# Samples' attention of a hybrid decoder step: probabilities turned ahead of the next scores, key copies on two engines

### What does this kernel compute?

```python
kg = gather(kb, ii).reshape(B, NSA_KV_HEADS, qbs, n_top * SLC_BLOCK, HEAD_DIM)
vg = gather(vb, ii).reshape(B, NSA_KV_HEADS, qbs, n_top * SLC_BLOCK, HEAD_DIM)
...
sc = jnp.einsum('bqgnd,bgqsd->bqgns', qb, kg) * scale
pr = masked_softmax(sc, mask)
return jnp.einsum('bqgns,bgqsd->bqgnd', pr.astype(vg.dtype), vg)
...
s = jnp.einsum('btgnd,bsgd->btgns', qg, k) * (HEAD_DIM ** -0.5)      # window_dense
p = masked_softmax(s, mask[None, :, None, None, :])
return jnp.einsum('btgns,bsgd->btgnd', p.astype(v.dtype), v)
...
o = (o_cmp.reshape(shp) * gates[..., 0:1] + o_slc.reshape(shp) * gates[..., 1:2]
     + o_win.reshape(shp) * gates[..., 2:3])
```

### What does the change do?

TensorE now turns a pair's probabilities between the next pair's turned keys and the next pair's scores, into the banks 7 and 0 (that the keys have just left) in place of 6 and 7. Of the six key groups ScalarE copies the first three and VectorE the last three, for every pair. ScalarE's order becomes: first exponential, the next pair's key copies, second exponential, copies of the probabilities (in pair 0 the key copies come first). VectorE's `masked` is split in three, the masks of the past may start before the new keys' scores are made, and `finish` of the pair before stands between the past half and the window half. The product that starts the output is made in 16 blocks of 32 rows by 64 columns, gathered in four column blocks of bank 0, in place of 4 products of 128 by 128, so that one VectorE multiplication takes it in place of four; the scores of the first pair's new keys no longer wait for that multiplication.

```diff
+def probs_bank(i):
+    return bank[0 if i % 2 else 7]
...
             for n in range(6):
                 q, i = n // 3, n % 3
                 b = 2 * a + q
-                u = 6 * a + n
                 if i == 0:
                     pe.wait_ge(sem(f"past_loaded{PLACE[b]}"), past_count(b))
                 if n >= 4:
-                    pe.wait_ge(sem("k_kept"), u - 6 if a else u - 3)
+                    pe.wait_ge(sem("k_kept"), 3 * a + n - 3)
+                if n == 3 and a == 1:
+                    pe.wait_ge(sem("oa_made"), 1)
                 if n == 3 and a >= 2:
                     pe.wait_ge(sem("o_ready"), a - 1)
                 for j in range(4):
...
                 ins.then_inc(sem("k_turned"), 1)
         def scores(a):
-            pe.wait_ge(sem("k_kept"), 6 * a + 3)
+            pe.wait_ge(sem("k_kept"), 3 * a + 3)
+            pe.wait_ge(sem("k_kept_dve"), 3 * a + 3)
             if a == 0:
-                pe.wait_ge(sem("first_k_kept"), 3)
                 pe.wait_ge(sem("cx_kept"), len(CU))
             for i in range(3):
                 if a >= 1 and i != 1:
                     pe.wait_ge(sem("b_read"), 2 * a - 1 if i == 0 else 2 * a)
                 for q in range(2):
-                    pe.matmul(bank[2 + i][q * NS:(q + 1) * NS, :], QD[1][:, 2 * a + q, :],
-                              kTb[q][:, i * 512:(i + 1) * 512], start=True, stop=True)
+                    ins = pe.matmul(bank[2 + i][q * NS:(q + 1) * NS, :], QD[1][:, 2 * a + q, :],
+                                    kTb[q][:, i * 512:(i + 1) * 512], start=True, stop=True)
+            ins.then_inc(sem("b_past_scored"), 1)
...
         def turn_probs(a):
             s = Sb[a % 2]
             for i in range(4):
-                u = 4 * a + i
                 pe.wait_ge(sem("b_probs"), 2 * a + (1 if i < 2 else 2))
-                if u >= 2:
-                    pe.wait_ge(sem("pT_kept"), u - 1)
+                if i >= 2:
+                    pe.wait_ge(sem("pT_kept"), 4 * a + i - 1)
+                elif a + 1 == NP_:
+                    pe.wait_ge(sem("o_ready"), a)
+                elif i == 0:
+                    pe.wait_ge(sem("k_kept"), 3 * a + 6)
+                else:
+                    pe.wait_ge(sem("k_kept_dve"), 3 * a + 4)
+                out = probs_bank(i)
                 if i < 3:
                     for j in range(4):
                         o = PARTS[4 * i + j]
-                        ins = pe.transpose(bank[6 + i % 2][:, j * P:(j + 1) * P], s[:, o:o + P], ident)
+                        ins = pe.transpose(out[:, j * P:(j + 1) * P], s[:, o:o + P], ident)
...
         outputs(pe, len(CU) - 1)
         pe.wait_ge(sem("vc_kept"), NP_)
         for a in range(NP_):
-            ins = pe.matmul(bank[5][:, a * P:(a + 1) * P], ssT[:, a, :], VC[:, a, :], start=True, stop=True)
+            for q in range(2):
+                for v in range(NKV):
+                    rr = slice(q * NS + 32 * v, q * NS + 32 * v + 32)
+                    ins = pe.matmul(bank[0][rr, a * HD:(a + 1) * HD], ssT[:, a, rr],
+                                    VC[:, a, v * HD:(v + 1) * HD], start=True, stop=True, skip_group_check=True)
         ins.then_inc(sem("s_valued"), 1)
-        pe.wait_ge(sem("oa_made"), 1)
         new_scores(0)
         for a in range(NP_):
             if a + 1 < NP_:
                 turn_keys(a + 1)
+            turn_probs(a)
+            if a + 1 < NP_:
                 scores(a + 1)
                 new_scores(a + 1)
-            turn_probs(a)
             values(a)
     @block.scalar
     def _(act):
-        def keep_keys(a, first=0, end=6):
-            for n in range(first, end):
-                u = 6 * a + n
-                act.wait_ge(sem("k_turned"), u + 1)
-                if a >= 1:
-                    act.wait_ge(sem("b_scored"), a)
-                act.activation(kTb[n // 3][:, n % 3 * 512:(n % 3 + 1) * 512], bank[KEY_BANKS[n % 4]][:, :], ACT.Copy
+        def keep_keys(a):
+            if a >= 1:
+                act.wait_ge(sem("b_scored"), a)
+            for n in range(3):
+                act.wait_ge(sem("k_turned"), 6 * a + n + 1)
+                act.activation(kTb[0][:, n * 512:(n + 1) * 512], bank[KEY_BANKS[n]][:, :], ACT.Copy
                                ).then_inc(sem("k_kept"), 1)
+        def exponentials(a, i):
+            lo, hi = ((0, NSLC), (NSLC, 1664))[i]
+            act.wait_ge(sem("b_maxed"), 2 * a + i + 1)
+            act.activation(Sb[a % 2][:, lo:hi], Sb[a % 2][:, lo:hi], ACT.Exp, bias=srs[:, 2 * a + i:2 * a + i + 1],
+                           accum_out=srs[:, 8 + 2 * a + i:9 + 2 * a + i]).then_inc(sem("b_probs"), 1)
         gelu_x(act, len(CU) - 1)
-        keep_keys(0, 0, 2)
+        keep_keys(0)
         gelu_sigmoid(act, len(CU) - 1)
-        keep_keys(0, 2, 3)
         for a in range(NP_):
-            if a + 1 < NP_:
+            if a == 0:
+                keep_keys(1)
+            exponentials(a, 0)
+            if 1 <= a < NP_ - 1:
                 keep_keys(a + 1)
-            for i, (lo, hi) in enumerate(((0, NSLC), (NSLC, 1664))):
-                act.wait_ge(sem("b_maxed"), 2 * a + i + 1)
-                act.activation(Sb[a % 2][:, lo:hi], Sb[a % 2][:, lo:hi], ACT.Exp, bias=srs[:, 2 * a + i:2 * a + i + 1],
-                               accum_out=srs[:, 8 + 2 * a + i:9 + 2 * a + i]).then_inc(sem("b_probs"), 1)
+            exponentials(a, 1)
             if a >= 1:
                 act.wait_ge(sem("b_valued"), a)
             for i in range(4):
                 act.wait_ge(sem("p_turned"), 4 * a + i + 1)
-                src = bank[6 + i % 2][:, :].rearrange("p (j r) -> p j r", j=4)
+                src = probs_bank(i).rearrange("p (j r) -> p j r", j=4)
                 src, dst = (src, PT[:, 4 * i:4 * i + 4]) if i < 3 else (src[0:NS, 0:2], PT[0:NS, 12:14])
                 act.activation(dst, src, ACT.Copy).then_inc(sem("pT_kept"), 1)
             if a == 2:
...
     @block.vector
     def _(dve):
-        def masked(a):
+        def keep_keys(a):
+            if a >= 1:
+                dve.wait_ge(sem("b_scored"), a)
+            for n in range(3, 6):
+                dve.wait_ge(sem("k_turned"), 6 * a + n + 1)
+                dve.tensor_copy(kTb[1][:, n % 3 * 512:(n % 3 + 1) * 512], bank[KEY_BANKS[n % 4]][:, :]
+                                ).then_inc(sem("k_kept_dve"), 1)
+        def new_masked(a):
+            return const("newneg")[:, a * NS:(a + 1) * NS]
+        def masked_past(a):
             s = Sb[a % 2]
-            new = const("newneg")[:, a * NS:(a + 1) * NS]
-            dve.wait_ge(sem("b_scored"), a + 1)
+            dve.wait_ge(sem("b_past_scored"), a + 1)
             if a >= 2:
                 dve.wait_ge(sem("p_turned"), 4 * (a - 1))
             for i in range(2):
                 dve.tensor_tensor(s[:, i * 512:(i + 1) * 512].rearrange("p (j c) -> p j c", c=64),
                                   bank[2 + i][:, :].rearrange("p (j c) -> p j c", c=64),
                                   bc(DMk[:, a, 8 * i:8 * i + 8], 64), ALU.add)
-            dve.tensor_tensor(s[:, PAST:NSLC], bank[5][:, 0:NS], new, ALU.add).then_inc(sem("b_read"), 1)
+        def masked_new(a):
+            s = Sb[a % 2]
+            dve.wait_ge(sem("b_scored"), a + 1)
+            dve.tensor_tensor(s[:, PAST:NSLC], bank[5][:, 0:NS], new_masked(a), ALU.add).then_inc(sem("b_read"), 1)
             dve.wait_ge(sem("b_read"), 2 * a + 1)
             dve.tensor_reduce(srs[:, 2 * a:2 * a + 1], s[:, 0:NSLC], AX, ALU.max, negate=True
                               ).then_inc(sem("b_maxed"), 1)
+        def masked_window(a):
+            s = Sb[a % 2]
             dve.tensor_tensor(s[:, NSLC:NSLC + DT], bank[4][:, 0:DT], const("winneg"), ALU.add)
             dve.tensor_copy(s[:, NSLC + DT:NSLC + WINB], bank[4][:, DT:WINB])
-            dve.tensor_tensor(s[:, NSLC + WINB:1664], bank[5][:, NS:2 * NS], new, ALU.add).then_inc(sem("b_read"), 1)
+            dve.tensor_tensor(s[:, NSLC + WINB:1664], bank[5][:, NS:2 * NS], new_masked(a), ALU.add
+                              ).then_inc(sem("b_read"), 1)
             dve.wait_ge(sem("b_read"), 2 * a + 2)
             dve.tensor_reduce(srs[:, 2 * a + 1:2 * a + 2], s[:, NSLC:1664], AX, ALU.max, negate=True
                               ).then_inc(sem("b_maxed"), 1)
         def finish(a):
+            if a == 0:
+                dve.wait_ge(sem("oa_made"), 1)
             dve.wait_ge(sem("b_probs"), 2 * a + 2)
             c = srs[:, 16 + 2 * a:18 + 2 * a]
             step(dve, dve.reciprocal(c, srs[:, 8 + 2 * a:10 + 2 * a]), "dve_done")
...
                                      ).then_inc(sem("o_ready"), 1)
         gelu_argument(dve, len(CU) - 1)
-        for n in range(3, 6):
-            dve.wait_ge(sem("k_turned"), n + 1)
-            dve.tensor_copy(kTb[1][:, n % 3 * 512:(n % 3 + 1) * 512], bank[KEY_BANKS[n % 4]][:, :]
-                            ).then_inc(sem("first_k_kept"), 1)
+        keep_keys(0)
```

(29 more changed lines are left out.)

### What did one profiled run look like?

One profiled execution on the slowest core, in us unless ns is written; L12 is line 12 of the kernel. 1 busy time (PEld: TensorE's weight loads), 2 busy tenths in 40 slices (PEclk: granted clock), 3 DMA queues, 4 the chain that ended last, 5 costly groups with the idle time before them and its releaser, 6 DMA issues. The chain is left out here.

```text
span 1982.7 us, 36926 instructions
## 1 busy us (share of the span) xinstructions
PE 1868.5 (94%) x15009; PEld 1725.6 (87%) x15009; DVE 1135.7 (57%) x1831; ACT 794.6 (40%) x1557; POOL 665.9 (34%) x452
## 2 busy tenths in 40 slices
PE   6999799998799999999999997999988999999999
PEld 6988466997699999999989875679967999999998
DVE  5588776454445555555538876765444454555553
ACT  4564366443534131313146633654445332313131
POOL 2432435230133333333323342543202333333331
PEclk8999899999999999999999997999999999999999
DMA  5221520424422222222222233222353222222221
GB/s 160 86 66 43 169 68 24 117 87 144 113 86 86 86 86 86 85 79 74 84 79 68 71 92 107 65 70 73 110 154 94 83 86 86 86 86 86 85 73 62
DMA packets 196054, 175.69 MB, mean 89 GB/s; under 512 B 11388, under 2 KB 189358, under 8 KB 195758
## 3 DMA queue, kind: packets, MB, share of 16 engines
q1 hardware_dynamic: 195778, 173.30, 28.8%
q10 hardware_dynamic: 108, 0.03, 0.0%
HBM read 162.67 MB, written 10.62 MB: 87 GB/s over the span
## 5 line engine op out<-in xcount | busy, mean ns | idle before, releaser
L419 POOL TENSOR_TENSOR WX<-RAW,WX 128x2048 fp32r<-128x2048 f32 (+1 forms) x46 | 210.4, 4575 | 353.9 <-ACT WX L415 353.9
L2527 DVE TENSOR_TENSOR sq<-sq 128x288 f32<-128x288 f32 x128 | 156.9, 1231 | 196.8 <-ACT sq L2493 196.8
L419 POOL TENSOR_TENSOR m_wl<-RAW,m_wh 128x2048 fp32r<-128x2048 f32 x36 | 166.1, 4615 | 302.2 <-ACT m_wh L415 302.2
L429 PE MATMUL bank<-UH,m_wh 128*128 128x288 f32 x640 | 188.8, 295 | 0.0
L431 PE MATMUL bank<-UH,m_wl 128*128 128x288 f32 x640 | 188.6, 295 | 0.0
L430 PE MATMUL bank<-UL,m_wh 128*128 128x288 f32 x640 | 188.5, 295 | 0.0
L431 PE MATMUL bank<-UH,WX 128*128 128x288 f32 x576 | 169.8, 295 | 0.0
L429 PE MATMUL bank<-UH,WX 128*128 128x288 f32 x576 | 169.7, 295 | 0.0
L430 PE MATMUL bank<-UL,WX 128*128 128x288 f32 x576 | 169.6, 294 | 0.0
L2546 DVE TENSOR_TENSOR OT<-bank,rstd 128x288 f32<-128x288 f32 x128 | 58.2, 454 | 184.9 <-PE bank L431 184.9
L2549 DVE TENSOR_TENSOR XT<-XT,OT 128x288 f32<-128x288 f32 x128 | 157.2, 1228 | 4.4
(11 more groups left out here) (392 smaller groups left out, 5341.5 us busy)
## 6 DMA issues: line engine op xcount, KB each, us to landing
RAW<-in_w_up SPq DMA_DIRECT2D x32, 1024.0 KB, 5.4
RAW<-in_w_down SPq DMA_DIRECT2D x32, 1024.0 KB, 5.3
RAW<-in_w_in SPq DMA_DIRECT2D x20, 1024.0 KB, 5.1
R<-in_cache_nsa_kv SPq DMA_DIRECT2D x128, 64.0 KB
HT<-in_cache_nsa_kv SPq DMA_DIRECT2D x128, 64.0 KB, 2.6
RAW<-in_w_in SPq DMA_DIRECT2D x8, 792.0 KB, 4.5
R<-in_cache_nsa_kv SPq DMA_DIRECT2D x48, 128.0 KB, 2.3
out<-R SPq DMA_DIRECT2D x10, 512.0 KB, 5.4
```

The source lines that it names most:

```text
L419: eng.tensor_tensor(S.granule(S.wl, i, w), S.granule(S.raw, i, w), S.granule(S.wh, i, w).bitcast(F32), ALU.subtract).then_inc(sem(S.name + ...
L429: pe.matmul(out, wh[:, c, cols], ah[:, c, n], start=(c == 0), stop=False)
L2527: dve.tensor_tensor(relu[n % 4], relu[n % 4], relu[n % 4], ALU.mult).then_inc(sem("relu_squared"), 1)
```

### How long did it take before?

| what | value |
| --- | --- |
| median of three runs | 1987.17 us (1984.4 to 1989.09) |
| the profiled execution, its time and its span | 1984.45 us, 1982.7 us |
| TensorE (PE) busy in the span | 1868.5 us, 94% |
| VectorE (DVE), ScalarE (ACT) busy in the span | 1135.7 us, 794.6 us |
| PE busy in the 59.5 us from 473.5 to 533 (this block, layer 0), granted clock | 43.34 us, 1.00 |
| DVE, ACT busy in the same 59.5 us | 28.95 us, 31.54 us |
| one pair on DVE: two mask adds, maximum of the past half, window copy, maximum of the window half | 1.29, 1.29, 0.67, 0.75 us |
| one pair on ACT: the two exponentials | 1.24, 0.81 us |
| three key groups copied by DVE (first pair) | 1.88 us |
| one pair on PE: four groups of probabilities turned, first start to last end (507.27 to 509.63) | 2.36 us |
| the block's end: values of the last pair end on PE; next block's first product starts | 530.74, 534.85 us |

### Did it help?

The edit hardly moved the run time (-0.23%).

The changed kernel takes 1983.28 us (median of 12 runs, 1977.94 to 1985.82) against 1988.05 us for the kernel before, run beside it. The ratio is 0.9977, with a 95% interval of 0.9968 to 0.9987: about 4.6 us faster, half of the 9 that were forecast. The median lies inside the forecast range of 1972.5 to 1986.0.

What follows compares the result with a forecast made beforehand. The prediction took a ring of waits between engines to bound the block; two pairs at about 1.1 us each, last pair 1 and start 1.5 made some 4.5 us a layer, 9 in all: 1978.5 us, range 1972.5 to 1986.0.

Steps and rivals of the forecast that it cites:

- A ring of waits from engine to engine: One block of each layer: no engine is full, and waits between engines bound it, 12.07 us a pair from scores to scores.
- the ring of a pair: Path from one pair's scores to the next in the new order: 10.7 to 11.2 us, about 1.1 less than 12.07.
- The forecast of 2.2 us a layer for two pairs: Scores to scores in each layer's block: about 1.1 us less than 12.07 a pair, for two pairs in a layer.
- The start: Block start: the 1.82 us wait for the multiplication and pair 0's wait for a key copy go, together about 1.5 us.
- The last pair: the step that failed: Last pair of each layer's block: its probabilities no longer queue behind the values, about 1 us gained.
- It reaches the end: After the block: the output projection follows directly, so the gain of some 4.5 us a layer, 9 in all, arrives.
- The rival: In the pairs, VectorE becomes the ring: about 13 us a pair, time near 1993 us; slower by over 0.2%: 0.05.

### Where the prediction held and where it failed

The main cause of the gain: TensorE turns a pair's probabilities while the next keys are being copied, so that a pair takes 10.78 us from scores to scores in place of 12.07 (11.91 for the first one in layer 1), and the start of the block became 1.0 us shorter. That is 3.4 us gained in layer 1 up to the last pair's scores. The last pair then gave 2.5 us back, and so the kernel gained 4.6 us and not 9. Layer 0 gained 5.2 and gave back 2.3, but about 1.75 us of the 5.2 came from a stall of TensorE in the one profiled execution before, which isn't to be credited to the change. The block so ended 2.0 us sooner in the two layers together; what else lies in the 4.6 us of the medians, these two traces don't place. That the median lies inside the forecast range owes to the width of the range, as the last pair went the other way.

With TensorE's old order alone put back, the copies still shared by two engines, a pair took 12.4 to 12.65 us and the kernel 1991.11 us (ratio to before 1.0021): without the new place of the turned probabilities the rest of the change gains nothing. In that run VectorE's finish, ahead of its key copies, waited 2.47 us for values; sharing with a later finish wasn't tried.

**What bounds the block.** "A ring of waits from engine to engine" holds. The prediction summed the ring of a pair (masks and maximum, first exponential, key copies, second exponential, probabilities copied and turned, scores) to 10.7 to 11.2 us; its terms as written add up to 10.6. The trace has 10.78, and along the same path: 2.78 from the masks to the first exponential, 1.20 to the key copies, 1.44 to the second exponential, 0.98 to the copies of probabilities, 1.54 to the scores, and 2.84 from there to the next masks. The forecast of 2.2 us a layer for two pairs was met with 2.42 in layer 1.

**The start.** The prediction let the scores of the first pair's new keys no longer wait for the multiplication that starts the output, and the scores of pair 0 no longer for a key copy behind the GELU: 1.5 us a layer. Measured is 1.0 (scores of pair 1 at 15.91 and not 16.92 us after the block's first turned key). The multiplication fell from 1.72 to 0.42 us and the wait for it went. But the scores of pair 0 still waited for VectorE's key copies, so they came only 0.86 us sooner, and the scores of pair 1 now stand behind the turned probabilities of pair 0. With TensorE's old order put back they came at 15.25, 1.67 us sooner than before: the new order spends 0.66 us of the start.

**The last pair: the step that failed.** It was forecast to gain about 1 us a layer, since its probabilities no longer queue behind the values of pair 2. It lost 2.3 and 2.5 us from its scores to the end of its values (16.72 and 16.92 us against 14.41). Its first probabilities were indeed turned 1.1 us sooner after its scores (7.95 us in place of 9.06 in layer 0). Before, they had waited 0.72 us beyond those values, for an exponential that stood behind ScalarE's copy of output weights (1.90 us); that copy now falls into an idle stretch. But from there on the pair lost time in two ways: in layer 0 the values started 0.8 us later after the scores than before, and took 1.5 us longer. The forecast counted neither.

- *The order.* In the last pair there are no next keys to copy, so nothing fills the time in which the finish of pair 2 stands between the mask halves: the window maximum and the second exponential wait for it, and TensorE's first two groups of probabilities wait for it too, though only the second goes to the bank that it reads. With the last pair alone put back (window half first, its own banks) the way from scores to values fell from 13.04 to 10.86 us, where it was 12.23 before the change, and the kernel took 1977.67 us. So the forecast gain was there, hidden by the order. More than half of that delay was a collision: the finish's gate multiplication took 1.48 us in place of 0.16, until GpSimd's 4.54 us subtraction ended. The earlier ScalarE had brought that subtraction forward into the finish of pair 2; before, it fell into the finish of pair 3, where the same multiplication took 2.45 us and nobody waited. With the subtraction held back, the values started 1.2 and 1.4 us sooner.
- *The clock.* In layer 0 TensorE waited 2.77 and then 1.90 us, its granted clock fell from 1.00 to 0.50 (2.4 to 1.2 GHz), and the 112 products of the values took 3.68 us in place of 2.17. With 40 idle transposes in those waits and nothing else changed, the clock stayed at 1.00 and the values took 2.18 us; the block was 2.0 and 2.6 us shorter up to the first product of the projection. The page "TensorE: Matmul & The Clock Gate" of the Trainium skill says the same in its Part 1 (What's actually happening): the array's clock has two states, set by how busy the engine has been, and idling brings the slow one. The traces agree, with 1.00 and 0.50.

With both repairs (the last pair put back, and idle transposes in its waits) the last pair's values ended at 49.93 us in layer 0, where the change had 54.20 and the kernel before 57.07 (all after the block's first turned key), and the kernel took 1974.60 us. So most of what was missing of the forecast was in the last pair, and in layer 0 it was of two separable kinds. In layer 1 with both repairs a stall of 1.75 us spoilt the comparison, so there the sum of the two isn't shown.

**"It reaches the end."** The prediction let every gain in the block reach the end, since the output projection follows directly. It does so only in part, as the first products of the projection run partly at half clock, and for how long differs from kernel to kernel. In the 6 us from the first product the mean granted clock was 0.58 and 0.73 before (layers 0 and 1), 0.76 and 0.75 after, but 0.51 and 0.50 with the last pair alone put back. From the first product to the norm sum that follows the projection it took 66.06 and 65.31 us before, 65.11 and 65.18 after, and 66.45 and 66.51 with the last pair put back: so 1.3 us a layer of what that repair gained went there. In layer 0 the change itself gained 0.95 us in this stretch, which no step of the forecast holds.

**The rival.** That VectorE would become the ring, at about 13 us a pair, didn't come about in the change: its work fitted, since TensorE turned probabilities during its key copies. With TensorE's old order it nearly did: the scores waited for those copies, at 12.4 to 12.65 us a pair.

What stays open is the stall put down to issue (1.46 us in one layer before, 1.75 us in one layer with both repairs, both within the values' products): no run here was made to find its cause.

### What carries over to other kernels?

A ring of waits shortens when an engine's idle stretch gets work that was to come later anyway; sum the ring from rows, and then do the sum again for the first and the last turn, where the filler is missing. For each new wait of TensorE ask what its clock does next: here two waits of 2.77 and 1.90 us cost their own length and then 1.5 us more in the products behind them. And when an engine gets ahead, look at what it sets off sooner and whom that meets.

### What did the runs show of the hardware?

- GpSimd's subtraction of 128x2048 elements held back a VectorE multiplication of 128x2 whose inputs both lie in SBUF, until its own end: 1.48 us in the change, 1.98 us when it was moved, 2.45 us before, against 0.16 us alone. The maximum of 128x1088 (1.29 us) and the mask adds from PSUM (1.29 us for two) ran beside it undelayed. The page "SBUF — State Buffer" of the Trainium skill states it under "SBUF: two separate sides": a VectorE operation with two SBUF inputs and a GpSimd operation share a pair of ports, which the first one keeps for its whole instruction. The traces agree: the multiplication ends within 0.02 us of the subtraction (519.67 and 519.65).
- With GpSimd's subtraction held back TensorE's first wait in the last pair was 1.82 us, with the last pair put back 1.78 us, and the clock fell in both (values at 0.50 and 0.54); with the waits filled by idle transposes it stayed at 1.00.
- The profile put TensorE's wait for VectorE's key copies down to issue (1.40 us in the change, 1.45 us with TensorE's old order put back), though it ends 0.1 us after those copies. In the change, PE and then DVE:

```profile
479.71 2.79 PE L2194 MATMUL bank<-KTS,R 128*64 128x512 f32 x12 [1.40 <-issue]
```

```profile
477.73 1.88 DVE L2319 COPY KTS<-bank 128x512 f32<-128x512 f32 x3
```
